# Two layers of a diffusion backbone: the order of two ScalarE steps in the attention loop

**Profile.** How to read it: one execution, slowest core, us unless ns; L and a number is a source line. 1 busy time by engine, 2 the same in 40 slices (tenths; PEclk the granted TensorE clock), 3 DMA queues, 4 the chain that set the end, 5 groups by cost and what they waited for, 6 DMA issues and landing times.

```text
span 1853.7 us, 25801 instructions
## 1 busy us (share of the span) xinstructions
PE 1786.3 (96%) x9086; PEld 1434.7 (77%) x9086; DVE 1241.4 (67%) x1460; ACT 1003.0 (54%) x1171; POOL 99.6 (5%) x148
## 2 busy tenths in 40 slices
PE   6999999899999999999998899999999999999997
PEld 3888746778888888887746778888888888888886
DVE  3565566453324233664665598989899889889997
ACT  4543356353222222553354577777777777777775
POOL 0263000000000000034000000000000000000000
PEclk9999999999999999999999799999999999999999
DMA  9322187222323222231285199999999999999997
GB/s 345 106 69 83 54 267 248 69 89 80 99 99 112 91 80 81 91 128 46 89 279 203 58 332 369 365 362 342 367 366 357 337 364 366 369 326 366 370 365 265
DMA packets 213165, 410.30 MB, mean 221 GB/s; under 512 B 13761, under 2 KB 62017, under 8 KB 213057
## 3 DMA queue, kind: packets, MB, share of 16 engines
q1 hardware_dynamic: 213056, 408.76, 63.2%
HBM read 407.66 MB, written 1.05 MB: 220 GB/s over the span
## 4 chain that ended last, share of the span: by engine, by line
PE 90%; DVE 4%; ACT 2%; issue 2%; DMA 1%; SPq 0%; POOL 0%; ACTq 0%; DVEq 0%; PEldq 0%
PE acc L818 26%; PE acc L892 20%; PE acc L822 13%; PE acc L896 10%; PE acc L970 2%; PE acc L1282 2%; PE tmp L958 2%; PE acc L1062 1%; PE acc L1040 1%; PE tmp L1111 1%; PE acc L958 1%; PE tmp L1260 1%; PE tmp L812 1%; PE tmp L1257 1%; PE tmp L1145 1%
## 5 line engine op out<-in xcount | busy, mean ns | idle before, releaser
L1996 DVE TENSOR_TENSOR w_lo<-e_raw,w_hi 128x2048 fp32r<-128x2048 f32 (+1 forms) x288 | 599.3, 2111 | 70.4 <-ACT w_hi L1503 69.5
L1503 ACT ACTIVATE w_hi<-e_raw 128x2048 fp32r<-128x2048 f32 (+1 forms) x288 | 504.8, 1774 | 148.1 <-PE acc L822 147.9
L892 PE MATMUL acc<-w_hi,hT_hi 128*128 128x512 f32 (+3 forms) x752 | 294.0, 392 | 7.9 <-DVE hT_lo L2460 6.5
L892 PE MATMUL acc<-w_hi,hT_lo 128*128 128x512 f32 (+3 forms) x752 | 287.9, 384 | 0.0
L818 PE MATMUL acc<-w_hi,hg_hi 128*128 128x512 f32 x704 | 278.4, 396 | 3.2 <-issue 1.4
L818 PE MATMUL acc<-w_hi,hg_lo 128*128 128x512 f32 x704 | 274.4, 390 | 0.0
L453 DVE TENSOR_TENSOR w_lo<-raw,w_hi 128x2048 fp32r<-128x2048 f32 (+2 forms) x68 | 153.0, 2266 | 108.2 <-ACT w_hi L450 106.8
L896 PE MATMUL acc<-w_lo,hT_hi 128*128 128x512 f32 (+3 forms) x752 | 196.3, 383 | 2.2 <-DVE w_lo L453 2.2
L822 PE MATMUL acc<-w_lo,hg_hi 128*128 128x512 f32 x704 | 189.0, 390 | 0.9 <-DVE w_lo L1996 0.9
L892 PEld LDWEIGHTS acc<-w_hi,hT_hi 128*128 128x128 f32 x752 | 142.3, 189 | 40.0 <-DVE hT_lo L2460 6.9
L450 ACT ACTIVATE w_hi<-raw 128x2048 fp32r<-128x2048 f32 (+2 forms) x68 | 125.6, 1871 | 87.4 <-PE acc L896 87.4
(11 more groups left out here) (328 smaller groups left out, 2391.6 us busy)
## 6 DMA issues: line engine op xcount, KB each, us to landing
e_raw<-moe_w_gate SPq DMA_DIRECT2D x183, 512.0 KB, 6.2
e_raw<-moe_w_up SPq DMA_DIRECT2D x180, 512.0 KB, 6.3
e_raw<-moe_w_down SPq DMA_DIRECT2D x176, 512.0 KB, 6.1
raw<-w_mod SPq DMA_DIRECT2D x86, 512.0 KB, 4.8
raw<-w_in SPq DMA_DIRECT2D x44, 512.0 KB, 4.7
raw<-ffn_w_gate SPq DMA_DIRECT2D x22, 512.0 KB, 4.1
raw<-ffn_w_up SPq DMA_DIRECT2D x22, 512.0 KB, 5.1
raw<-ffn_w_down SPq DMA_DIRECT2D x20, 512.0 KB, 5.0
```

The costliest lines, as they stand in the source:

```text
L892: nc.tensor.matmul(bank[:, 0:bb - a], st[:, k0 + kk, t * P:(t + 1) * P], hi[:, kk, a:bb], start=(first and kk == 0 and st is st_hi), stop= ...
L1503: ins = nc.scalar.activation(hi, src, ACT.Copy)
L1996: ins = tt(lo, src, hi.bitcast(F32), ALU.subtract)
```

**Timings so far.**

| | before |
|---|---|
| median of 3 runs | 1857.7 us (1855.59 to 1859.08) |
| profiled execution, own time | 1855.59 us |
| its span | 1853.7 us |
| PE busy | 1786.3 us (96%) |
| DVE busy | 1241.4 us (67%) |
| ACT busy | 1003.0 us (54%) |
| chain that ended last | PE 90%, DVE 4%, ACT 2%, issue 2%, DMA 1% |
| DMA, mean over the span | 221 GB/s |

**Task.**

```python
def sdpa(q, k, v, scale):
    s = jnp.einsum("bhgqd,bhgkd->bhgqk", q, k).astype(jnp.float32) * scale
    p = jax.nn.softmax(s, axis=-1).astype(v.dtype)
    return jnp.einsum("bhgqk,bhkv->bhgqv", p, v)

# differential attention: two softmax maps per head (g = 0, 1)
    def combine(o):
        o = o[:, :, 0] - lam.astype(o.dtype) * o[:, :, 1]
        ...
# latent attention: one softmax map per head
```

**Patch.** In each step of ScalarE's attention loop the exponentials of unit u are issued before the copy of the transposed probabilities of unit u-2, instead of after it. Nothing else is changed: the same instructions with the same waits.

```diff
                 for u in range(len(us) + 2):
+                    if u < len(us):
+                        kind, t, h = us[u]
+                        keys = TOK if t >= 2 else CTX
+                        act.wait_ge(*sig("least").at((l, u)))
+                        if u >= 2:
+
+                            act.wait_ge(*sig("probsT_ps").at((l, u - 2)))
+                        ng = 2 if kind == "da" else 1
+                        for g in range(ng):
+                            ins = nc.scalar.activation(probs[:, u % 2, g, 0:keys], tmp[2 * (u % 2) + g][:, 0:keys], ACT.Exp,
+                                                       bias=unit_stats[:, u % 4, g:g + 1], scale=-1.0, accum_out=unit_stats[:, u % 4, 2 + g:3 + g])
+                            if g == ng - 1:
+                                ins.then_inc(*sig("exp").did((l, u)))
                     if u >= 2:
                         kind, t, h = us[u - 2]
                         nk = (TOK if t >= 2 else CTX) // P
                         act.wait_ge(*sig("probsT_ps").at((l, u - 2)))
                         if u >= 4:
                             act.wait_ge(*sig("o_ps").at((l, u - 4)))
                         nc.scalar.activation(probsT[:, u % 2, 0:nk, :], acc[0][:, 0:nk * P].rearrange("p (s q) -> p s q", s=nk), ACT.Copy).then_inc(*sig("probsT").did((l, u - 2)))
-                    if u < len(us):
-                        kind, t, h = us[u]
-                        keys = TOK if t >= 2 else CTX
-                        act.wait_ge(*sig("least").at((l, u)))
-                        if u >= 2:
-
-                            act.wait_ge(*sig("probsT_ps").at((l, u - 2)))
-                        ng = 2 if kind == "da" else 1
-                        for g in range(ng):
-                            ins = nc.scalar.activation(probs[:, u % 2, g, 0:keys], tmp[2 * (u % 2) + g][:, 0:keys], ACT.Exp,
-                                                       bias=unit_stats[:, u % 4, g:g + 1], scale=-1.0, accum_out=unit_stats[:, u % 4, 2 + g:3 + g])
-                            if g == ng - 1:
-                                ins.then_inc(*sig("exp").did((l, u)))
```

More of the change, by code:

```diff
@@ L1777, in _ @@
                 for u in range(len(us) + 2):
-                    if u >= 2:
-                        kind, t, h = us[u - 2]
-                        nk = (TOK if t >= 2 else CTX) // P
-                        act.wait_ge(*sig("probsT_ps").at((l, u - 2)))
-                        if u >= 4:
-                            act.wait_ge(*sig("o_ps").at((l, u - 4)))
-                        nc.scalar.activation(probsT[:, u % 2, 0:nk, :], acc[0][:, 0:nk * P].rearrange("p (s q) -> p s q", s=nk), ACT.Copy).then_inc(*sig("probsT").did((l, u - 2)))
                     if u < len(us):
@@ L1797, in _ @@
                                 ins.then_inc(*sig("exp").did((l, u)))
+                    if u >= 2:
+                        kind, t, h = us[u - 2]
+                        nk = (TOK if t >= 2 else CTX) // P
+                        act.wait_ge(*sig("probsT_ps").at((l, u - 2)))
+                        if u >= 4:
+                            act.wait_ge(*sig("o_ps").at((l, u - 4)))
+                        nc.scalar.activation(probsT[:, u % 2, 0:nk, :], acc[0][:, 0:nk * P].rearrange("p (s q) -> p s q", s=nk), ACT.Copy).then_inc(*sig("probsT").did((l, u - 2)))
                     for g in range(1, len(MOD_GROUPS[l])):
```

**Outcome.** Slower: a run takes 0.8% more time than it did.

The changed kernel took 1871.62 us (median of 4 runs, 1871.17 to 1871.94); the kernel before 1857.82 us (4 runs, 1855.59 to 1859.08). That is 13.8 us more. All 14 executions of the changed kernel on record, the profiled one among them, lie between 1867.82 and 1875.88 us with a median of 1872.18 us, 14.4 us above the kernel before. The ratio is 1.008 with a 95% interval from 1.0066 to 1.0094, so the change costs between 12.3 and 17.5 us.

A forecast was written before the change was run, and what follows sets the result against it. TensorE was taken to bound the stretch (layer 0 attention units, busy 82.2 of 85 us). Slips of 4.8 and 1.8 + 1.5 + 1.3 us made about 9 us, nearly all carried to the end: 1866.5 us, range 1860.5 to 1872 us.

The forecast's parts named there:

- The wait that costs the time: Attention units: TensorE's next transposes wait for the late copy, ending at 286.57 instead of 284.36, and slip about 0.95 us.
- the sum: Both attention stages: slips in steps without a slice, 4.8 and 1.8 + 1.5 + 1.3 us, together about 9 us.
- Absorbed almost exactly: Steps with a modulation slice (1.06 us) between the transposes: the slip of about 0.95 us is hidden there.
- a 512-key differential step: Five such attention steps without a slice: transposes slip 0.95 us each, 4.8 us in all.
- a 256-key one: Three 256-key differential attention steps without a slice: estimated slip 0.6 us each, 1.8 us in all.
- a 256-key latent one: Three attention steps without a slice, called short latent ones in the prediction: 0.5 us each, 1.5 us or so.
- that 0.2 us: The rest of the attention steps without a slice: estimated slip 0.2 us each, 1.3 us or so in all.
- the full clock of the stretch: Layer 0 attention units: TensorE busy 82.2 of 85 us at full clock; no cost given for a fall.
- The strongest way to the other side: Attention stages: slips vanish or 1 us is gained through freed score banks, 1857 us; chance of same 0.12, faster 0.03.

**Why the prediction had the wait right and was 5 to 6 us short.**

The kernel does attention in units; in each step of ScalarE's loop the change put the exponentials of unit u ahead of the copy of the transposed probabilities of unit u-2. The forecast was 1866.5 us, 9 us more than before, and slower with a chance of 0.85. It took 1871.62 us in the median of four runs, 13.8 us more, and 1872.18 us in the median of all 14: at the upper bound of the range given (1872 us), just inside it by the four and just outside by the 14. The wait that costs the time was foreseen. The step that failed is the sum: it priced the two steps with a table load like their neighbours, at 0.2 to 0.5 us each, where they grew by 1.44 and 1.50 us, and it put TensorE's clock at nothing, where 2.7 us were lost at half clock.

**The main cause, as forecast.** The next unit's transposes write the PSUM bank that the copy reads, so they wait for the copy; the copy now stands behind exponentials that themselves wait for VectorE's minimum. The old order fitted the 0.60 us copy into that wait. In the profile TensorE's transposes waited for the copy once before (0.4 us) and 14 times after (11.6 us). Two runs show that it acts through this bank and not through the order as such: with a second bank for the transposes of layer 1, in the new order, that stage grew by 2.2 instead of 7.1 us (2.7 us of the difference are the clock, which stayed full there), and the second bank in the old order changed nothing (1857.82 us against 1857.62).

**Where it costs, as forecast.** Steps in which TensorE also does a slice of the modulation product (1.06 us) were said to hide the late copy. With the new order in these 28 of 48 steps alone the kernel took 1859.53 us, a ratio of 1.0005 (0.9996 to 1.0014). "Absorbed almost exactly" was nearly right: 1 us or so was left over by the medians, 2.6 us by the trace, where single steps grew by up to 0.7 us.

**The size of a slip, right for its kind.** The forecast of 0.95 us for a 512-key differential step was measured as 0.94, 0.94 and 0.95 us in three of the five steps counted, 0.72 and 0.29 in the two others; 0.6 for a 256-key one as 0.58, 0.57 and 0.46; 0.5 for a 256-key latent one as 0.55 and 0.62 in two steps and 0.01 in the third. Everything but the two terms named below made about 9.2 us in the two traces, where 9 was said. That the two agree so well is luck in part: the steps at the end of each stage, which have no slice behind them, were put at 0.2 us each, and two of them grew by 0.95 and 0.75 us. Nine steps were left for that 0.2 us, which makes 1.8 us and not the 1.3 us of the forecast.

**What the sum left out: the two steps with a table load.** The exponentials of one step in each layer stand behind a reload of the function table after a Sqrt, 1.28 us in the trace. In the old order the copy ran ahead of that load; in the new one the load, too, lies between the transposes and their copy. These steps grew by 1.44 and 1.50 us. The Trainium skill, "ScalarE: Activation LUTs", section "What ACT_TABLE_LOAD costs", gives about 1283 ns for the load and a drain of about 1380 ns with every switch; the trace agrees on the load, with 1.28 us, and shows no such drain between the Sqrt and the exponentials (0.02 us ahead of the load, 0.01 us behind it). The load was visible in the kernel before, where it stood behind the copy of its own step and held up only the following one, by 0.41 us in layer 1.

**And the half clock at the end of layer 1.** The forecast named the full clock of the stretch and left it at that. In the changed kernel the granted clock fell from 1.00 to 0.50 at 999.9 us, at the end of a pause of 1.32 us in layer 1's table step; four transposes took 1.09 instead of 0.60 us, the product with the values 1.81 instead of 1.00 us, and the last period and the way to the next stage grew by 1.07 and 1.59 us, 2.7 us in all. The kernel before had full clock in these units and its own fall, at 995.0 us, only behind them. The Trainium skill, "TensorE: Matmul & The Clock Gate", part 1, gives 2.4 GHz for a busy TensorE and 1.2 GHz for an idle one; the rows agree on the two levels, 1.00 and 0.50.

With 1.44 + 1.50 us for the two steps, 2.7 us for the clock and 9.2 us for the rest the traces give 14.8 us for the two stages, where the medians differ by 13.8 us (four runs) or 14.4 us (14 runs). That the steps with a table load cost what the sum left out is shown by putting the copy back in its old place in these two steps alone: the kernel took 1866.26 us, 5.4 us less than the changed one, the two periods were as before (1.52 and 3.11 us), and the clock was full to the end of the units. What makes the clock fall stays open. With the new order in the last two steps of layer 1 alone, the one with the table load and the one behind it, the kernel took 1862.07 us, 4.4 us more than before, with half clock in its trace; with the step of the table load alone it took 1858.9 us (ratio 1.0002, 0.9993 to 1.0011) at full clock, after a pause of the same 1.20 us, where 1861.5 to 1862.5 us had been expected. In the first of these two the clock was down 0.67 us before the second late copy began, so that copy did not bring it down.

**The strongest way to the other side** (slices and queues hide the longer chain, 1857 us) held, nearly, for the steps with slices and for most of the others not. The exponentials being earlier gave no stage any time back: TensorE asks for them two units later.

**What to carry to other kernels.**

When two instructions of one queue change places, ask of each what waits for it next and when its own inputs come: the short one with an impatient reader belongs in the gap in which the long one would wait anyway. Go through the loop for the odd steps as well (a table load, the end of a stage without filler work), since a late instruction drags everything that stands ahead of it in the queue, loads included. In a stage that lives from dense TensorE work, a new pause of about a microsecond can cost more than its length: here a step that grew by 1.5 us was followed by 2.7 us lost at the lower clock. It need not, as the next section shows, so a forecast should carry it as a case of its own with a chance.

**What the runs showed of the hardware that was not expected.**

- TensorE's granted clock fell to 0.50 at or just behind a single pause of 1.2 to 1.3 us in an otherwise busy stretch in two kernels (in the changed one TensorE was busy 5.95 of the 6 us up to 998), but not after a pause of 1.20 us in two others, and not in layer 0 of the changed kernel, where pauses of 1.36 and 1.27 us, at 271.5 and 313.5 us, left it at 1.00. With the new order in the steps with a slice alone it fell, at 999.6 us, without any pause of over 0.6 us in the last steps. The pause alone does not decide.
- The same TensorE work at the same spacing was followed by half clock in one trace and by full clock in another (the new order in the last two steps of layer 1 and in the first of these alone: the two programs differ in what TensorE sees only behind the fall). One trace of a kernel does not tell its clock in every execution.
- Changing ScalarE's table between Sqrt and Exp took the 1.28 us load and nothing beside it: the load started at 997.38 us, 0.02 us after the Sqrt had ended, and the exponential at 998.67 us.
